# Last attention: output pieces split in halves and quarters, compressed evacuations moved by a head, one reordering at the end

### What does this kernel compute?

```python
def nsa_mixer(q_raw, gate_logits, q_gain, kc, vc, ks, vs, kw, vw, rel_bias):
    q = rmsnorm(q_raw.reshape(b, s, G, Hg, hd), q_gain) * (hd ** -0.5)
    gates = jax.nn.sigmoid(gate_logits.reshape(b, s, G, Hg, N_BRANCH))
    ...
        o_c = jnp.einsum('bghqc,bcgd->bqghd', p_c.astype(vc.dtype), vc)
    ...
        return gb[..., 0:1] * o_c + gb[..., 1:2] * o_s + gb[..., 2:3] * o_w

def second_block(...):
    ...
        y_mem = memory_attention(q_mem, mem_k, mem_v, mem_q_gain[layer])
        x = x + jnp.concatenate([y_tok, y_mem], axis=-1) @ w_out[layer]
        hm = rmsnorm(x, mlp_norm[layer])
        x = x + jnp.square(jax.nn.relu(hm @ w_up[layer])) @ w_down[layer]
```

### Which lines change?

On ScalarE the rounding of `w_out` pieces 1, 2 and 3 leaves `used` and is done in two halves each, at heads 9 and 10, 12 and 13, 20 and 21; before, whole pieces were rounded at heads 12, 18 and 20. On VectorE the rests of these pieces are taken in four quarters each, over heads 10 to 13, 13 to 17 and 22 to 26; before, whole at 12, 18 and 20. VectorE's rest of the first MLP piece leaves head 25 and comes after the heads. VectorE's second and third compressed evacuations move from heads 20 and 21 to 21 and 22, TensorE's third compressed product from head 21 to 22, and the turning of output blocks 2 and 3 from head 22 to 23, on all engines. At the end VectorE does `rest_pair(4)` ahead of the MLP pieces' rests.

```diff
--- before.py
+++ after.py
@@ -529,6 +529,10 @@
 
         CATS = [(src, dst, a) for src, dst in ((qcat, qT), (kcat, kT)) for a in range(0, MLA_H, 2)]
         NJ = MLA_H + DSA_H
+
+        HALVES_2 = {9: ((1, 0),), 10: ((1, 1),), 12: ((2, 0),), 13: ((2, 1),), 20: ((3, 0),), 21: ((3, 1),)}
+        QUARTERS_2 = {10: ((1, 0), (1, 1)), 11: ((1, 2),), 13: ((1, 3), (2, 0)), 15: ((2, 1),), 17: ((2, 2), (2, 3)),
+                      22: ((3, 0),), 23: ((3, 1),), 25: ((3, 2),), 26: ((3, 3),)}
 
         ROWS_2 = 10
         BESIDE_2 = ((0, 0, 2), (0, 2, 4), (0, 4, 6), (0, 6, 8), (0, 8, 10), (0, 10, 11), (0, 11, 12), (0, 12, 13), (0, 13, 14),
@@ -797,6 +801,18 @@
                         act.wait_ge(E["piece_used"], p - RH + 1)
                     nc.scalar.activation(w_hi[:, p % RH, 0:piece_width(p)], raw[:, p % RR, 0:piece_width(p)],
                                          ACT.Copy).then_inc(E["hi_ready"], 1)
+                    n["split"] += 1
+
+            def split_half(p, half):
+
+                assert n["split"] == p
+                if half == 0:
+                    act.wait_ge(raw_in[p % RR], LANDED[p])
+                    act.wait_ge(E["piece_used"], p - RH + 1)
+                w = piece_width(p) // 2
+                i = nc.scalar.activation(w_hi[:, p % RH, w * half:w * half + w], raw[:, p % RR, w * half:w * half + w], ACT.Copy)
+                if half:
+                    i.then_inc(E["hi_ready"], 1)
                     n["split"] += 1
 
             def squares(segments, scratch, done):
@@ -1321,8 +1337,6 @@
                                                          hgel[:, c:c + 30].rearrange("p (g c) -> p g c", g=NSA_G)
                                                          .unsqueeze(2).broadcast_to([P, NSA_G, 4, NCMP]), ACT.Copy)
                         k.then_inc(E["rep_done"], 1)
-                    if i == 12:
-                        used(("cmp", 1), 0)
                     if i == 15:
 
                         act.wait_ge(E["cl_done"], 1)
@@ -1332,14 +1346,12 @@
                         t = i - 16
                         act.wait_ge(E["ct_done"], t + 1)
                         nc.scalar.activation(PTc[:, 384 * t:384 * t + 384], PS[1][:, 0:384], ACT.Copy).then_inc(E["cte_a"], 1)
-                    if i == 18:
-                        used(("cmp", 1), 1)
                     if i == 19:
                         rounded_pair(0)
-                    if i == 20:
-                        used(("w_out", 1), 0)
-                    if i == 22:
+                    if i == 23:
                         rounded_pair(2)
+                    for piece, half in HALVES_2.get(i, ()):
+                        split_half(FIRST[("w_out", 1)] + piece, half)
                     if i == 25:
                         used(("w_out", 1), 1)
                 rounded_pair(4)
@@ -1406,6 +1418,19 @@
                     w = piece_width(p)
                     nc.vector.tensor_tensor(w_lo[:, p % RH, 0:w], raw[:, p % RR, 0:w],
                                             w_hi[:, p % RH, 0:w].bitcast(F32), ALU.subtract).then_inc(E["lo_ready"], 1)
+                    n["split"] += 1
+
+            def split_quarter(p, part):
+
+                assert n["split"] == p
+                if part == 0:
+                    dve.wait_ge(E["hi_ready"], p + 1)
+                    dve.wait_ge(E["piece_used"], p - RH + 1)
+                w = piece_width(p) // 4
+                c = slice(w * part, w * part + w)
+                i = nc.vector.tensor_tensor(w_lo[:, p % RH, c], raw[:, p % RR, c], w_hi[:, p % RH, c].bitcast(F32), ALU.subtract)
+                if part == 3:
+                    i.then_inc(E["lo_ready"], 1)
                     n["split"] += 1
 
             def rest_T(kn, dst, gain, at=0):
@@ -2188,21 +2212,17 @@
                                                      .broadcast_to([P, NT, NSA_H]), ALU.mult))
                     if i in (8, 12, 16, 20, 24):
                         group(i // 4 - 1)
-                    if i in (18, 20, 21):
-                        compressed_out({18: 0, 20: 4, 21: 8}[i])
-                    if i == 18:
-                        used(("cmp", 1), 1)
+                    if i in (18, 21, 22):
+                        compressed_out({18: 0, 21: 4, 22: 8}[i])
                     if i == 19:
                         rest_pair(0)
-                    if i == 20:
-                        used(("w_out", 1), 0)
-                    if i == 22:
+                    if i == 23:
                         rest_pair(2)
-                    if i == 25:
-                        used(("w_out", 1), 1)
+                    for piece, part_ in QUARTERS_2.get(i, ()):
+                        split_quarter(FIRST[("w_out", 1)] + piece, part_)
                 group(6)
+                rest_pair(4)
                 used(("w_out", 1), 2)
-                rest_pair(4)
                 n["J"] += NL
                 n["O"] += NL
                 n["G"] += 10
@@ -3066,8 +3086,8 @@
                             c = t * 384 + a * P
                             m = nc.tensor.transpose(PS[1][:, a * P:a * P + P], pc[:, c:c + P], ident)
                         m.then_inc(E["ct_done"], 1)
-                    if i in (18, 20, 21):
-                        a = {18: 0, 20: 4, 21: 8}[i]
+                    if i in (18, 20, 22):
+                        a = {18: 0, 20: 4, 22: 8}[i]
                         if a == 0:
                             pe.wait_ge(E["cte_a"], 2)
                             pe.wait_ge(E["vd_ready"], 1)
@@ -3103,9 +3123,9 @@
                 scores(1)
                 wide_product(("q", 1), B_IN - MEM_W - 512, ("mix", 1), fresh=False, between_=between_)
                 for i in range(MEM_H, NL):
-                    if i in (6, 19, 22):
-                        pe.wait_ge(E["o_evac"], G0 + {6: GROUP_OUT[0], 19: COMP_OUT[0], 22: COMP_OUT[2]}[i])
-                        turned_pair({6: 6, 19: 0, 22: 2}[i])
+                    if i in (6, 19, 23):
+                        pe.wait_ge(E["o_evac"], G0 + {6: GROUP_OUT[0], 19: COMP_OUT[0], 23: COMP_OUT[2]}[i])
+                        turned_pair({6: 6, 19: 0, 23: 2}[i])
                     if i + 1 < NL:
                         scores(i + 1)
                     compressed(i)
```

### Where does the old version spend its time?

How to read it: one execution, slowest core, us unless ns; L and a number is a source line. 1 busy time by engine, 2 the same in 40 slices (tenths; PEclk the granted TensorE clock), 3 DMA queues, 4 the chain that set the end, 5 groups by cost and what they waited for, 6 DMA issues and landing times.

```text
span 1526.3 us, 24442 instructions
## 1 busy us (share of the span) xinstructions
PE 1432.3 (94%) x10298; PEld 1348.2 (88%) x10298; DVE 882.7 (58%) x1183; ACT 683.6 (45%) x984; POOL 182.6 (12%) x174
## 2 busy tenths in 40 slices
PE   7998999999899899999998977899999998899998
PEld 6997999999789799999996766899998887799997
DVE  5476655546556666545567654555457864464554
ACT  5534543345436346333456332444445653354442
POOL 2001210011110112000021200211112320010000
PEclk9999999999999999999999986899999997899999
DMA  7621355554453034765534440355544431245562
GB/s 221 197 103 64 105 196 173 190 193 146 129 165 128 28 111 164 258 217 170 192 129 140 170 143 4 118 183 180 205 169 154 148 111 38 84 135 186 176 194 82
DMA packets 159657, 225.10 MB, mean 147 GB/s; under 512 B 19081, under 2 KB 127625, under 8 KB 159548
## 3 DMA queue, kind: packets, MB, share of 16 engines
q1 hardware_dynamic: 159548, 223.55, 44.4%
HBM read 222.44 MB, written 1.09 MB: 146 GB/s over the span
## 4 chain that ended last, share of the span: by engine, by line
PE 82%; DVE 10%; issue 4%; ACT 3%; POOL 1%; DMA 0%; DVEq 0%; ACTq 0%; SPq 0%; POOLq 0%
PE ps L2346 17%; PE ps L2347 16%; PE ps L2348 16%; PE ps L2338 4%; PE ps L2339 4%; PE ps L2340 4%; PE ps L2625 2%; DVE xT L1431 2%; DVE w_lo L1407 2%; PE ps L2626 2%; PE ps L2627 2%; ACT w_hi L798 2%; PE ps L2977 1%; DVE h L1446 1%; PE ps L2859 1%
## 5 line engine op out<-in xcount | busy, mean ns | idle before, releaser
L1407 DVE TENSOR_TENSOR w_lo<-raw,w_hi 128x2048 fp32r<-128x2048 f32 (+4 forms) x209 | 478.6, 2295 | 284.3 <-ACT w_hi L798 282.1
L2346 PE MATMUL ps<-xT,w_hi 128*128 128x256 f32 x1600 | 465.4, 291 | 12.9 <-DVE w_lo L1407 6.9
L798 ACT ACTIVATE w_hi<-raw 128x2048 fp32r<-128x2048 f32 (+4 forms) x209 | 392.2, 1879 | 163.0 <-PE ps L2348 80.1
L2347 PE MATMUL ps<-xT,w_hi 128*128 128x256 f32 x1600 | 458.1, 286 | 0.0
L2348 PE MATMUL ps<-xT,w_lo 128*128 128x256 f32 x1600 | 457.8, 286 | 0.0
L2346 PEld LDWEIGHTS ps<-xT,w_hi 128*128 128x128 f32 x1600 | 312.4, 195 | 17.2 <-DVE w_lo L1407 12.8
L2347 PEld LDWEIGHTS ps<-xT,w_hi 128*128 128x128 f32 x1600 | 312.8, 195 | 0.7
L2348 PEld LDWEIGHTS ps<-xT,w_lo 128*128 128x128 f32 x1600 | 312.4, 195 | 0.0
L2346 PE MATMUL ps<-hT,w_hi 128*128 128x256 f32 x640 | 182.7, 285 | 5.4 <-DVE hT L1894 4.6
L2347 PE MATMUL ps<-hT,w_hi 128*128 128x256 f32 x640 | 182.1, 285 | 0.0
L2348 PE MATMUL ps<-hT,w_lo 128*128 128x256 f32 x640 | 182.0, 284 | 0.0
(11 more groups left out here) (330 smaller groups left out, 2048.9 us busy)
## 6 DMA issues: line engine op xcount, KB each, us to landing
raw<-in_w_up_dram SPq DMA_DIRECT2D x54, 1024.0 KB, 5.4
raw<-in_w_down_dram SPq DMA_DIRECT2D x54, 1024.0 KB, 4.9
raw<-in_w_gate_dram SPq DMA_DIRECT2D x22, 1024.0 KB, 5.1
raw<-in_w_in_dram SPq DMA_DIRECT2D x14, 1024.0 KB, 5.2
raw<-in_a_w_in_dram SPq DMA_DIRECT2D x10, 1024.0 KB, 5.2
raw<-in_w_o_dram SPq DMA_DIRECT2D x8, 1024.0 KB, 4.9
raw<-in_w_ple_gate_dram SPq DMA_DIRECT2D x8, 1024.0 KB, 4.9
raw<-in_w_out_dram SPq DMA_DIRECT2D x8, 1024.0 KB, 4.8
```

The lines of the kernel that those rows point to most:

```text
L798: nc.scalar.activation(w_hi[:, p % RH, 0:piece_width(p)], raw[:, p % RR, 0:piece_width(p)], ACT.Copy).then_inc(E["hi_ready"], 1)
L1407: nc.vector.tensor_tensor(w_lo[:, p % RH, 0:w], raw[:, p % RR, 0:w], w_hi[:, p % RH, 0:w].bitcast(F32), ALU.subtract).then_inc(E["lo_ready ...
L2346: nc.tensor.matmul(out_, w[0][:, kk, c], x(0, k), start=start and j == 0, stop=False, skip_group_check=True)
L2347: nc.tensor.matmul(out_, w[0][:, kk, c], x(1, k), start=False, stop=False, skip_group_check=True)
```

### How fast was the old version?

| what | value |
|---|---|
| time, median of 3 runs | 1528.13 us (1528.01 to 1532.13) |
| profiled execution | 1528.11 us, span 1526.3 us |
| TensorE (PE) busy | 1432.3 us, 94% |
| VectorE (DVE) busy | 882.7 us, 58% |
| ScalarE (ACT) busy | 683.6 us, 45% |
| chain that ended last | PE 82%, DVE 10%, issue 4%, ACT 3% |

### What did the forecast say?

The matmul engine's order, served by short VectorE and ScalarE steps, was taken to bound the last attention, with a serial end. Terms 4 + 4.5 + 7.7 = 16 us, less about 1: 15 us won, 1513 us, range 1505 to 1522.

### Faster or slower?

New time over old: 0.985, so faster.

The changed kernel took 1505.66 us (median of 5 runs, 1504.44 to 1506.38) against 1528.01 us for the kernel before, measured beside it (median of 5 runs). The ratio is 0.985, 95% interval 0.9834 to 0.9866. The profiled execution has a span of 1503.9 us, 22.4 us less than before. Nearly all of it lies between head 12 of the last attention and the start of the last MLP's products.

The account below looks back on a forecast made before the run.

Parts of the forecast that it names:

- the two gaps: In the last attention's middle the matmul engine stands 2.14 and 2.83 us; removing most of this wins about 4.5 us.
- the half clock behind them: After the stands, granted clock is 0.50 over 20.4 us and 0.63 over 4.6 us; 7.7 us counted as won.
- the end: After output piece 2, taking the last blocks' rests first spares the matmul engine 5.0 us; 4 us counted.
- heads 13 to 18: Stretch of 20.4 us at clock 0.50 would hold about 10 us of matmuls; 6 us counted as won.
- 1 us taken off for nothing: Quarters waiting for ScalarE's halves were expected to cost about 1 us of the 16 us sum.
- The second gap: Matmul engine waits 2.83 us for compressed output; third product a head later removes most, plus 1.7 us of clock.
- who paces heads 13 to 18 at full clock: VectorE and ScalarE were held to set these heads' pace, so 6 of 10 us were counted.
- The way to a slower kernel: Quarters waiting for halves open gaps in heads 10 to 17, half clock 20 us more: about 1533 us, slower 0.04.

### Why was the prediction right in direction and too small?

**The main cause.** The kernel got 22.4 us shorter, and half of that is one gap of the matmul engine and the half clock behind it. Before, VectorE took the whole rest of output piece 1 (what rounding leaves over of 1 MB of weights; 2.33 us) at head 12, ahead of the evacuation that frees the accumulators for the values of head 12. The matmul engine stood 2.14 us, and was then granted half its clock, 1.2 GHz of 2.4, for 20.4 us. With that one step put back into the changed kernel the gap (2.23 us) and the half clock came back, heads 13 to 18 took 24.0 us in place of 14.8, and the span grew by 11.8 us, of which gap and heads make 11.4. With the same whole step one head earlier, where no evacuation stands behind it, the kernel took 1505.3 us, and the changed one beside it 1504.8 us. The remaining shares: with the compressed products put back at their old heads, heads 20 to 24 took 4.2 us longer; the new order at the end, put alone into the kernel before, made the way from the last turning (the transposition of the last output blocks) to the MLP 14.31 in place of 20.72 us.

**How far off.** The forecast was 15 us won, 1513 us; measured were 22.4 us, 1505.66 us. That is within the range of 1505 to 1522 us by 0.7 us only. The mechanism was the forecast one in its outline, with the two gaps, the half clock behind them and the end; but most terms were too small: heads 13 to 18 by 3.2 us, the end by 2.4, a wait that was left out by its 1.1, and 1 us taken off for nothing, against 0.9 counted too much for the second gap.

**The step that failed: who paces heads 13 to 18 at full clock.** The prediction saw that the half clock followed the gap and halved the 20.4 us to about 10, but then counted 6, holding that VectorE and ScalarE would set the pace. They did not: at clock 1.00 the matmul engine was busy 14.77 of 14.90 us in these heads, VectorE 10.96 us and ScalarE 7.94. The stretch shrank from 24.06 to 14.83 us, so the term was 9.2 and not 6. The profile before pointed there already: in the 20.40 us at half clock the matmul engine was busy 20.34, VectorE only 6.53 and ScalarE 5.08.

**The end was mis-sized: 4 us forecast, 6.4 measured.** The forecast took the 5.0 us that the matmul engine waited for the last rests and subtracted for the two MLP rests that VectorE still takes ahead of the residual. The residual did start only 3.8 us earlier after the last turning (10.23 us behind it before, 6.46 after). What was missed comes behind that start: before, the residual waited 1.47 us more for last blocks that ran at a granted clock of 0.57 (the mean from 1331.3 to 1336.5 us), and the last four rests behind it took 4.79 us; after, the last blocks were done when VectorE came, and the four took 3.74 us. The two make 2.5 of the other 2.65 us. Of the four, three began while GpSimd was at work before, two after; these took 1.5 us each, the others 0.48.

**The second gap, ahead of the third compressed product, was about right.** Forecast: some 2.4 us of gap and 1.7 us of clock. From the transposes of head 20 to those of head 24 the time fell from 18.0 to 14.8 us, so 3.2 against 4.1: the gap of 2.83 us went, but a new one of 0.84 us came at head 23. With the move undone in the changed kernel the same stretch took 4.2 us more; the half clock was longer there than before the change (about 7 us against 3).

**Two smaller terms.** The forecast took off 1 us for quarters that wait for ScalarE's halves. VectorE waited 0.54 us for the first one, and no gap of the matmul engine came of it. The forecast left out that the first MLP piece's rest had held back a head's logits at head 25: 1.1 us more.

**The cause was named too narrowly.** The forecast said that quarters placed earlier remove the gap. That holds two things, size and place, and only the place was needed for piece 1: with the whole rest at head 11 the kernel took 0.55 us more than with the quarters, within the intervals of both. Quarters left at head 12 were not tried, and for pieces 2 and 3 no run took the quarters back.

**The way to a slower kernel did not open.** The forecast named one: quarters that wait for halves open new gaps in heads 10 to 17, and the half clock lasts 20 us longer. Such gaps did not appear. Yet a half clock at another place was a real danger: with piece 1 alone changed in the kernel before, the clock fell after head 19 and took 4.2 us of the gain back.

### What carries over to other kernels?

A step in an engine's program order costs what stands behind it: before cutting a long step into pieces, look for a slot with no evacuation behind it that the matmul engine waits for. When a short gap is followed by rows of half clock, price the gap with the whole stretch behind it, and read that stretch's busy times at half clock. Here TensorE was busy nearly all of it and VectorE a third, and 9.2 us of the 10.2 that half the stretch holds came back with the clock. Behind a serial wait that goes away, follow the next engine too: here the residual stopped waiting for the last blocks as well.

### What was not expected of the hardware?

The clock did not answer to the length of the gap alone. Gaps of 2.14, 2.23 and 2.23 us at head 13 were each followed by about 20 us of half clock, in all three kernels that had them; the five traces without a gap there stayed at full clock through heads 13 to 18. A gap of 2.83 us ahead of the third compressed product went with 3 to 7 us at half clock in three kernels and with none in a fourth, whose clock had come back from half some 2 us before that gap. A gap of 1.56 us at head 19 was followed by full clock in seven traces and by about ten microseconds of half clock in one, with the same matmuls around it.

The times and mean clocks of all runs, most of them without a trace, fit such a difference from run to run. With piece 1 alone changed, one run of four took 1516.76 us at a mean clock of 0.970, the others 1519.82 to 1520.67 at 0.966 to 0.967. With the whole rest at head 11, one of four took 1509.71 us at 0.967, the others 1504.01 to 1505.41 at 0.971 to 0.972. Where the clock fell in these runs is not shown; the nine runs of the changed kernel all lie at 0.971 to 0.972.

The Trainium skill, in "TensorE: Matmul & The Clock Gate", section "What's actually happening", says that a monitor sets the clock by how busy the engine has recently been, with 1.2 and 2.4 GHz as the two states, and that the window it looks at runs freely and does not start anew with the kernel. The traces agree on the two levels: inside the stretches above the granted clock reads 0.50 or 1.00, and a value between them only where a window holds both. A free-running window would let one gap fall differently from run to run; no run here shows what decided it, and that stays open.
